# Attention in steps of two, two and one units, three-part sums of squares, and pooling matmuls placed one block later

**Profiler page.** How to read it: one execution, slowest core, us unless ns; L and a number is a source line. 1 busy time by engine, 2 the same in 40 slices (tenths; PEclk the granted TensorE clock), 3 DMA queues, 4 the chain that set the end, 5 groups by cost and what they waited for, 6 DMA issues and landing times.

```text
span 2401.2 us, 32616 instructions; the slowest of 8 cores (2394.0 to 2401.2 us)
## 1 busy us (share of the span) xinstructions
PE 2345.2 (98%) x11104; PEld 1043.3 (43%) x11104; DVE 974.4 (41%) x1542; ACT 875.8 (36%) x1276; POOL 106.6 (4%) x202
## 2 busy tenths in 40 slices
PE   5999999999999999999999999999999999999997
PEld 2444344444444444444444444444444444444443
DVE  2244444533345333453434524345243452424532
ACT  2222535622246222462225622355223552225421
POOL 1000000000000000000000000000000000000000
PEclk9999999999999999999999999999999999999999
DMA  9999798699998999958896576755766445453443
GB/s 181 158 182 188 130 160 136 121 189 190 182 181 155 200 210 196 188 129 214 218 186 166 129 225 188 176 148 154 214 195 173 126 159 168 157 176 108 143 149 122
DMA packets 61615, 406.37 MB, mean 169 GB/s; under 512 B 7184, under 2 KB 7312, under 8 KB 27280
## 3 DMA queue, kind: packets, MB, share of 16 engines
q0 software_dynamic: 28624, 180.99, 46.2%
q1 hardware_dynamic: 32832, 223.30, 27.6%
HBM read 527.56 MB, written 57.67 MB: 244 GB/s over the span
## 4 chain that ended last, share of the span: by engine, by line
PE 89%; DMA 5%; DVE 2%; ACT 2%; issue 1%; DVEq 0%; POOL 0%; SPq 0%; ACTq 0%; POOLq 0%
PE ps L313 24%; PE ps L321 24%; PE ps L342 24%; PE ps L492 4%; PE ps L464 3%; PE ps L377 2%; DMA wr<-wgu 2%; PE ps L451 2%; PE ps L414 2%; DMA wr<-wd 2%; PE ps L400 1%; DMA scratch<-wr 1%; PE ps L270 1%; ACT rr L607 1%; ACT rr L610 1%
## 5 line engine op out<-in xcount | busy, mean ns | idle before, releaser
L313 PE MATMUL ps<-hT,wr 128*128 128x512 bf16 x2800 | 663.4, 380 | 7.9 <-DMA wr<-wgu 6.1
L321 PE MATMUL ps<-hT,wr 128*128 128x512 bf16 x2800 | 662.3, 379 | 0.0
L342 PE MATMUL ps<-hid,wr 128*128 128x512 bf16 x2816 | 639.6, 379 | 3.2 <-DMA wr<-wd 3.1
L722 DVE TENSOR_TENSOR hid<-sg,ps 128x512 bf16<-128x512 f32 x352 | 242.0, 688 | 846.9 <-PE ps L321 774.7
L559 ACT ACTIVATE sg<-ps 128x512 f32<-128x512 f32 x352 | 210.1, 597 | 859.0 <-PE ps L313 858.7
L313 PEld LDWEIGHTS ps<-hT,wr 128*128 128x128 bf16 x2800 | 273.8, 98 | 346.4 <-issue 22.1
L321 PEld LDWEIGHTS ps<-hT,wr 128*128 128x128 bf16 x2800 | 274.1, 98 | 331.2 <-issue 3.3
L342 PEld LDWEIGHTS ps<-hid,wr 128*128 128x128 bf16 x2816 | 273.2, 98 | 320.5 <-issue 12.5
L541 ACT ACTIVATE nsq<-xt 128x512 f32<-128x512 f32 x224 | 140.6, 628 | 285.8 <-DVE xt L781 235.2
L628 ACT ACTIVATE PT<-ps,gd 128x1024 bf16<-128x1024 f32 (+3 forms) x156 | 167.5, 1079 | 120.2 <-DVE ps L861 119.9
L781 DVE SCALAR_TENSOR_TENSOR xt<-ps,xt 128x512 f32<-128x512 f32 x128 | 88.5, 691 | 238.2 <-PE ps L342 237.2
(11 more groups left out here) (74 smaller groups left out, 1005.6 us busy)
## 6 DMA issues: line engine op xcount, KB each, us to landing
wr<-wgu POOLq DMA_DIRECT2D x99, 1024.0 KB, 13.5
wr<-scratch SPq DMA_DIRECT2D x99, 1024.0 KB, 5.4
wr<-wd POOLq DMA_DIRECT2D x69, 704.0 KB, 8.7
wr<-scratch SPq DMA_DIRECT2D x59, 704.0 KB, 4.1
scratch<-wr SPq DMA_DIRECT2D x28, 1024.0 KB, 10.2
wr<-win POOLq DMA_DIRECT2D x18, 1024.0 KB, 14.3
xt<-x SPq DMA_DIRECT2D x7, 2048.0 KB, 17.5
y<-xt SPq DMA_DIRECT2D x7, 2048.0 KB, 15.0
```

The lines of the kernel that those rows point to most:

```text
L313: ins = e.matmul(bank(j % 2), lhsT=w[:, 0, c, lo:lo + 128], rhs=h[:, c, :], start=(c == 0), stop=(c == NDC - 1))
L321: ins = e.matmul(bank(2 + j % 2), lhsT=w[:, 1, c, lo:lo + 128], rhs=h[:, c, :], start=(c == 0), stop=(c == NDC - 1))
L342: ins = e.matmul(bank(dc % 2), lhsT=w[:, fc, :], rhs=hid[:, fc, :], start=(fc == 0), stop=(fc == NFC - 1))
L722: e.tensor_tensor(out=hid[:, j, :], in0=sg[:, j % 2, :], in1=bank(2 + j % 2), op=ALU.mult).then_inc(v_hid, 1)
```

**Old kernel.**

| what | value |
|---|---|
| time, median of 3 runs | 2404.25 us (lowest 2402.36) |
| profiled execution: its time, span of its slowest core | 2402.7 us, 2401.2 us |
| TensorE busy, mean granted clock of that core | 98% of the span, 0.997 |
| VectorE, ScalarE busy | 41%, 36% |
| chain that ended last | PE 89%, DMA 5%, DVE 2%, ACT 2% |
| waits of TensorE: first and last float32 sums (L270) | 18.5 us in 2 |
| waits of TensorE: pooling matmul (L424) for rr of ScalarE | 9.9 us in 8 |
| waits of TensorE: weights from DMA (L313, L342) | 9.2 us in 8 |
| waits of TensorE: weighted sums (L464) for scaled heads (L866, L868) | 2.7 us in 5 |
| 69 down matmuls in a row | 14.89 us from the first's start to the next group's, 0.216 us each |
| residual addition on VectorE (L781) | 0.69 us each |

**Reference program.**

```python
x = x + 0.5 * swiglu_ffn(rmsnorm(x, ffn1_norm), ...)      # x: (8, 4096, 1024) float32, D_FF 2816
x = x + hybrid_mixer(rmsnorm(x, mix_norm), ...)
x = x + 0.5 * swiglu_ffn(rmsnorm(x, ffn2_norm), ...)
x = rmsnorm(x, final_norm)

def hybrid_mixer(h, ...):
    q, k, v, u = split(h @ w_in, 4)                       # 512 columns each
    a = chunked_attention(q, k, v, ...)   # 8 heads of 64, chunks of 64 frames, own + 8 previous chunks
    p = multiscale_pool(u, ...)           # 4 groups of 128: trailing mean minus frame, 128x128 map, scale
    return concatenate([a, p]) @ w_out
```

**Change tried.** Attention units are taken in steps: (0, 1), (2, 3) and, in all tiles but the first, (4), for each pair of heads. A step is a run of down matmuls, then the scores of the next step's units, then the weighted sums of its own. The runs are 7 at the start and then 20, 12 and 8 in turn (18 and 11 in tile 0; 14, 8 and 7 in the last tile); before they were 20, 5, 5, 5, 5 (19, 4, 4, 4; 15, 4, 4, 4, 4). The sum of squares of all norms but four is split by VectorE into three bfloat16 parts, and three bfloat16 matmuls with ones replace the float32 matmul. Each pooling matmul is moved behind the next block of values, and the fourth behind the third of the down matmuls that follow.

```diff
@@ -143,6 +143,12 @@
     landed = {n: 16 * sum(cast[m] == cast[n] for m in range(n % NR, n + 1, NR)) for n in range(len(units))}
+    whole = [st_["norm"] for st_ in plan if st_["kind"] in ("NX", "DT")]
+    def whole_before(q):
+        return sum(norm_no[nm] < q for nm in whole)
     def a_units(i):
         return 16 if i == 0 else 20
@@ -157,18 +163,23 @@
     def pair_end(i, n):
         return n % (a_units(i) // 4) == a_units(i) // 4 - 1
-    def d_groups(i):
-        if i == 0:
-            return [19 if n % 4 == 0 else 4 for n in range(16)] + [8]
-        if i == NT - 1:
-            return [15 if n % 5 == 0 else 4 for n in range(20)] + [8]
-        return [20 if n % 5 == 0 else 5 for n in range(20)] + [16]
-    def chunks_done(i, n):
-        g = d_groups(i)
-        return range(sum(g[:n]) // NFC, sum(g[:n + 1]) // NFC)
+    def steps(i):
+        per = a_units(i) // 4
+        parts = [(0, 1), (2, 3)] if per == 4 else [(0, 1), (2, 3), (4,)]
+        units_ = [tuple(per * hp + u for u in part) for hp in range(4) for part in parts]
+        sizes = {0: (18, 11), NT - 1: (14, 8, 7)}.get(i, (20, 12, 8))
+        out = [(7, units_[0], ())]
+        for k, weigh in enumerate(units_):
+            out.append((sizes[k % len(parts)], units_[k + 1] if k + 1 < len(units_) else (), weigh))
+        out.append(((HELD if i in (0, NT - 1) else 8) * NFC - sum(o[0] for o in out), (), ()))
+        return out
+    def chunks_done(i, k):
+        g = [o[0] for o in steps(i)]
+        return range(sum(g[:k]) // NFC, sum(g[:k + 1]) // NFC)
     with ExitStack() as es:
         E = es.enter_context
...
@@ -264,10 +277,16 @@
         def tensor_program(e):
             def token_sums(nm):
                 q = norm_no[nm]
-                e.wait_ge(v_add, 7 * q + 7)
                 if q >= 1:
                     e.wait_ge(a_nln, q)
-                e.matmul(bank(7), lhsT=onesf[:], rhs=nacc[:, q % 2, :], start=True, stop=True).then_inc(p_sum, 1)
+                if nm in whole:
+                    e.wait_ge(v_add, 7 * q + 7)
+                    e.matmul(bank(7), lhsT=onesf[:], rhs=nacc[:, q % 2, :], start=True, stop=True).then_inc(p_sum, 1)
+                else:
+                    for k in range(3):
+                        e.wait_ge(v_split, 5 * (q - whole_before(q)) + (1, 3, 5)[k])
+                        ins = e.matmul(bank(7), lhsT=onesb[:], rhs=split[:, k, :], start=(k == 0), stop=(k == 2))
+                    ins.then_inc(p_sum, 1)
             def gate_up(s_, st_):
                 g, n0 = gu_no[s_], first_unit[s_]
@@ -416,13 +435,16 @@
                     ins.then_inc(p_v, 1)
                     if ts == 0:
                         head_sums(7)
-                    if ts >= 2:
-                        e.wait_ge(a_pool, 4 * i + ts - 1)
                     else:
-                        e.wait_ge(a_ln, 8 * i + 7 + ts)
-                    e.wait_ge(v_dT, 4 * i + ts + 1)
-                    e.matmul(bank(6 + ts % 2), lhsT=poolw[:, ts, :], rhs=apT[:, 4 + ts, :], start=True,
-                             stop=True).then_inc(p_pool, 1)
+                        pooled(i, ts - 1)
+            def pooled(i, g):
+                if g >= 2:
+                    e.wait_ge(a_pool, 4 * i + g - 1)
+                else:
+                    e.wait_ge(a_ln, 8 * i + 7 + g)
+                e.wait_ge(v_dT, 4 * i + g + 1)
+                e.matmul(bank(6 + g % 2), lhsT=poolw[:, g, :], rhs=apT[:, 4 + g, :], start=True, stop=True).then_inc(p_pool, 1)
             def score_blocks(i, b):
@@ -470,16 +492,15 @@
                 i = st_["a"]
                 e.wait_ge(v_qk, 8 * i + 6)
                 m = 0
-                for n, size in enumerate(d_groups(i)):
-                    for k in range(size):
-                        if n == 0 and k == 6:
-                            scores(i, 0)
-                            scores(i, 1)
+                for k, (size, score, weigh) in enumerate(steps(i)):
+                    for _ in range(size):
+                        if k == 0 and m == 3:
+                            pooled(i, 3)
                         down_mm(s_, m)
                         m += 1
-                    if n + 2 < a_units(i):
-                        scores(i, n + 2)
-                    if n < a_units(i):
+                    for n in score:
+                        scores(i, n)
+                    for n in weigh:
                         weighted(i, n)
             def out_projection(s_, st_):
...
@@ -608,14 +629,19 @@
                                      bias=epsc[:, 0:1]).then_inc(a_ln, 1)
                         e.wait_ge(a_ln, n + 1)
                         e.activation(out=rr[:, r % 2, :], in_=rr[:, r % 2, :], func=AF.Exp, scale=-0.5).then_inc(a_rr, 1)
+                def pooled(g):
+                    e.wait_ge(p_pool, 4 * i + g + 1)
+                    e.activation(out=apT[:, 4 + g, :], in_=bank(6 + g % 2), func=AF.Copy,
+                                 scale=prm[:, PSC + g:PSC + g + 1]).then_inc(a_pool, 1)
                 for ts in range(4):
                     e.wait_ge(p_v, 4 * i + ts + 1)
                     e.activation(out=V[:, 4 * (i % 2) + ts, :, 0:3:2, :],
                                  in_=bank(4 + ts % 2).rearrange("p (a e d) -> p a e d", a=4, e=2),
                                  func=AF.Copy).then_inc(a_v, 1)
-                    e.wait_ge(p_pool, 4 * i + ts + 1)
-                    e.activation(out=apT[:, 4 + ts, :], in_=bank(6 + ts % 2), func=AF.Copy,
-                                 scale=prm[:, PSC + ts:PSC + ts + 1]).then_inc(a_pool, 1)
+                    if ts > 0:
+                        pooled(ts - 1)
+                pooled(3)
             def exp_scores(i, n):
                 hp, b = a_unit(i, n)
...
@@ -696,6 +720,21 @@
                     e.wait_ge(v_add, m)
                 e.tensor_tensor(out=nacc[:, q % 2, :], in0=nacc[:, q % 2, :], in1=nsq[:, m % 2, :],
                                 op=ALU.add).then_inc(v_add, 1)
+                if c == NDC - 1 and nm not in whole:
+                    parts(q)
+            def parts(q):
+                n = 5 * (q - whole_before(q))
+                left = nacc[:, q % 2, :]
+                e.wait_ge(v_add, 7 * q + 7)
+                e.wait_ge(p_sum, q)
+                for k in range(3):
+                    if k > 0:
+                        e.wait_ge(v_split, n + 2 * k - 1)
+                        e.tensor_tensor(out=left, in0=left, in1=split[:, k - 1, :], op=ALU.subtract).then_inc(v_split, 1)
+                        e.wait_ge(v_split, n + 2 * k)
+                    e.tensor_copy(out=split[:, k, :], in_=left).then_inc(v_split, 1)
             def normed(nm, c):
@@ -871,22 +910,21 @@
             def down_attention(s_, st_):
                 i = st_["a"]
                 nm = ("NM" if st_["f"] == 1 else "NF", st_["t"])
-                bias(i, 0)
-                bias(i, 1)
-                late = []
-                for n in range(a_units(i) + 1):
-                    done = list(chunks_done(i, n))
+                late, ended = [], None
+                for k, (_, score, weigh) in enumerate(steps(i)):
+                    done = list(chunks_done(i, k))
                     for dc in done:
                         residual(s_, st_, dc)
-                    if n > 0 and pair_end(i, n - 1):
-                        heads_scaled(i, a_unit(i, n - 1)[0])
-                    if n + 2 < a_units(i):
-                        bias(i, n + 2)
+                    if ended is not None:
+                        heads_scaled(i, ended)
+                    ended = a_unit(i, weigh[-1])[0] if weigh and pair_end(i, weigh[-1]) else None
+                    for n in score:
+                        bias(i, n)
                     for dc in late:
                         add_square(nm, dc)
                     late = [] if st_["hold"] else done
-                    if st_["norm"] is not None and 2 <= n < 10:
-                        normed(st_["norm"], n - 2)
+                    if st_["norm"] is not None and 1 <= k < 9:
+                        normed(st_["norm"], k - 1)
                 for dc in late:
                     add_square(nm, dc)
...
```

More of the change, by code:

```diff
@@ L192, in build_program @@
         nacc = sb("nacc", [128, 2, T], F32)
+        split = sb("split", [128, 3, T], BF16)
+        onesb = sb("onesb", [128, 128], BF16)
         rstd = sb("rstd", [128, 2, T], F32)
@@ L228, in build_program @@
         v_hid, v_res, v_mres = sem("v_hid"), sem("v_res"), sem("v_mres")
-        v_add, v_h = sem("v_add"), sem("v_h")
+        v_add, v_h, v_split = sem("v_add"), sem("v_h"), sem("v_split")
         v_tree, v_dT, v_qk, v_bias, v_o = sem("v_tree"), sem("v_dT"), sem("v_qk"), sem("v_bias"), sem("v_o")
@@ L233, in build_program @@
         bank = lambda b: ps[:, b * 512:(b + 1) * 512]
-        SETUP = 4
+        SETUP = 5
         TREE = (2, 3, 4, 5)
@@ L509, in out_projection @@
                         out_mm(dc, fc, fc == 0, fc == 7)
```

(17 more changed lines are left out.)

**Predicted.** TensorE, busy for 98% of the span, was taken to bound the kernel. The terms 6 + 12 + 2.7 - 7.5 - 1 - 3 - 1 gave about 8 us less: 2396 us, range 2384 to 2404.

**Effect.** Run time stayed within half a per cent, down by 0.23%.

The changed kernel takes 2398.9 us (median of 15 runs; before 2404.49 us in the same sessions). The ratio is 0.9977, with a 95% interval of 0.9968 to 0.9986: 5.6 us less, between 3.4 and 7.7 us. In some executions of either kernel the cores of one die run at a lower granted clock and take some per cent longer; the ratio is of the others. The profiled execution took 2398.4 us with a span of 2396.9 us on its slowest core, core 0, at a mean granted clock of 0.996. The start, the end and a few stages around 600 us that wait for weights make that difference. They sum to between 287 and 295 us on the cores of either kernel.

What follows compares the result with a forecast made beforehand.

Steps and rivals of the forecast that it cites:

- The sums, 6 us forecast: Sums of squares in 28 of 32 norms: 0.21 us saved in each, 6 us; VectorE's five extra steps fit into slack.
- Fewer visits to the scores, 12 us forecast: Attention: a tile visits the 64-row scores 12 times instead of 19, tile 0 8 instead of 15; 12 us less.
- 8.5 us forecast for the heads: Weighted sums wait for heads scaled after the third chunk's residual addition: 7.5 us for six middle tiles, about 1 in tile 0.
- 3 us for the exponentials: Last tile's attention: a run of 14 is too short for the denominators and two exponentials; 3 us more.
- 2.7 us of earlier waits: Such waits in attention in the kernel before, 2.7 us, should go, at least in part.
- All terms of the steps together: Attention: 12 us of fewer visits and 2.7 us of earlier waits, against 7.5, 1 and 3 us of new waits.
- The pooling matmuls, 0 to 2 us more forecast: Pooling: the 9.9 us wait only moves to the third block of values; a fourth pooling matmul adds 0 to 2 us.

**Why the prediction was right.**

The forecast of 2396 us in a range of 2384 to 2404 held: the kernel takes 2398.9 us, 5.6 us less than before (3.4 to 7.7). The range reached up to the time before, so it tests the size of the gain little; the terms of the sum test more. The main cause of the outcome: the shorter sums of squares bring as much as the whole change does. The steps of attention save about 12 us of visits to the scores but lose most of that to waits, and the moved pooling matmuls take back what is left. With the sums changed alone the kernel took 5.3 us less, with the steps changed alone 2.9 us less, and with the pooling matmuls moved alone 4.3 us more; that adds up to 3.9 us less, against 5.6 us for all together, as close as intervals of some 2.5 us each let one see.

**The sums, 6 us forecast.** A float32 matmul with ones held TensorE for 0.86 us, three bfloat16 matmuls for 0.65 us, in 28 norms: 28 x 0.21 = 5.9 us, against 5.3 us measured with this part alone. VectorE's chain of five steps (0.43 us for each cast, 0.69 us for each subtraction) takes 3.1 us. In the changed kernel it ended 0.9 to 16 us before TensorE started the first of the three matmuls, in one of the 28 norms only 0.27 us before, and no trace has a wait of TensorE for the parts. So the steps fit into slack, as forecast, but barely in one place. One wait of 1.2 us for VectorE's gate products, once on core 0 of the changed kernel and on none of the other cores, was not followed up. The Trainium skill (FP8 and Floating Point Precision, TensorE Precision Notes) says that a true float32 product goes four times through the array; the trace agrees, 0.86 us being four matmul times of 0.216 us.

**Fewer visits to the scores, 12 us forecast.** With units taken in steps TensorE goes to the 64-row scores 56 times less. A visit costs about 0.22 us beyond its matmuls, before and after, with one unit or two in the step. In a middle tile there are 7 visits fewer. With the wait for the heads taken away, by scaling them ahead of the residual addition, a middle tile's stage was 1.32 us shorter than before although it also held one pooling matmul more (0.22 us): 1.54 us for 7 visits, as forecast. The Trainium skill (TensorEngine Tiling (Array Packing), Key Properties) says that a change of tiling mode drains TensorE; this agrees with 0.1 us lost on the way to the 64-row scores and 0.1 us on the way back.

**The waits that eat it, 8.5 us forecast for the heads and 3 us for the exponentials, with 2.7 us of earlier waits to go at least in part.** A step's run of 20 down matmuls contains the end of the third chunk, and VectorE's program has that chunk's residual addition ahead of scaling the heads. VectorE stood idle for 2.78 us there while the work that TensorE needed next was behind in its queue. TensorE lost 1.36 us in each of six middle tiles (forecast 1.25), which cancels the 1.5 us of fewer visits. Exchanging the two items on VectorE and nothing else brought 8.9 us and shortened each of these stages by 1.35 us and that of tile 0 by 1.2 (forecast about 1), which shows the cause. In the last tile, where the run is 14, the scores waited 2.5 us for exponentials. Of the earlier waits for scaled heads the last tile's 1.3 us went; in tile 0 1.1 us stayed of 1.6. All terms of the steps together forecast 3.2 us less, and the stages of the kernel with the steps alone add up to 2.7 us less.

**The pooling matmuls, 0 to 2 us more forecast.** The direction was right: the wait of 9.9 us ended with ScalarE, and the next block of values needed ScalarE's copy of the first block 0.15 us before it started in any case. Taking the first wait away uncovered the second one, 13.2 us in 8 tiles, and with the pooling matmuls moved alone P stayed as long as before. The size was too small, and this is the term that was mis-sized: I put it at 1 us in the sum. In the changed kernel it costs 0.22 us in each of eight tiles, 1.7 us, for the fourth pooling matmul, which no longer fits into waiting time, and about 1.7 us more in tile 0 on seven of the eight cores, where TensorE's clock fell after the longer wait. The forecast had no term for the clock. That puts the sum at -5.9 - 2.7 + 1.7 + 1.7 = -5.2 us, with 2.7 us for the steps by the stages of their own trace; measured were 5.6 us, forecast 8.

What stays open is what decides whether the clock falls in tile 0: the wait was the same on every core, and with the pooling matmuls moved alone the clock fell on four of eight. What that adds to the time of the core that ends last can't be told from noise by the runs.

**What to carry to other kernels.**

A wait in the list is worth only what the next wait behind it leaves: before removing it, look up which event the matmul after that one needs and whether that event comes earlier too. When work is regrouped into longer runs, check on every engine what its program has ahead of the result that is wanted soon: an in-order engine that waits for the end of a run holds back what was ready long before, and the remedy can be the exchange of two items. A change that lets several parts gain and lose a few us each is read stage by stage; the stage that was changed most may show no gain at all.

**What the runs showed of the hardware.**

I had not expected the clock to matter in a kernel that keeps TensorE busy for 97% of its span. In tile 0 of the changed kernel TensorE waited 2.02 us ahead of the third block of values, with one pooling matmul between that wait and the block before it. The eight matmuls behind that wait took 2.5 us instead of 1.73, and the next eight 2.4 us. Timeline, and busy time in stretches (us of the stretch, then for each engine busy us and count, granted clock, DMA share and GB/s):

```profile
249.78 2.73 PE L433 MATMUL ps<-wr,hT 128*128 128x512 bf16 x8 [2.02 <-ACT V L639]
252.30 0.63 PE L447 MATMUL ps<-apT,poolw_s 128*128 128x512 bf16 x1
252.73 2.56 PE L433 MATMUL ps<-wr,hT 128*128 128x512 bf16 x8
```

```profile
247.00:249.70 2.70, 0.64 (x3) 0.10 (x1) 1.21 (x3) 2.52 (x6) 0.00 (x0) 1.00 0.97 173
249.70:251.00 1.30, 1.23 (x5) 0.53 (x6) 0.30 (x1) 0.99 (x2) 0.00 (x0) 0.87 0.85 173
251.00:252.30 1.30, 1.30 (x4) 0.44 (x3) 0.00 (x0) 0.00 (x0) 0.00 (x0) 0.50 0.47 99
252.30:254.00 1.70, 1.70 (x5) 0.59 (x4) 0.00 (x0) 1.17 (x2) 0.00 (x0) 0.50 0.08 17
```

The granted clock is 1.00 while the engine is nearly idle, falls to 0.50 (1.2 instead of 2.4 GHz) after it has begun to work again, and is back at 1.00 before 255.3. P of tile 0 became 1.68 us longer by it. Seven of the eight cores show this fall in the changed kernel, four with the pooling matmuls moved alone, and none in the kernel before, with the sums alone or with the steps alone. Core 6 of the changed kernel has the same wait and no fall, its next blocks taking their usual 1.73 us; in the kernel before the same spot had a wait of 1.84 us and then smaller gaps, with the clock at 1.00 throughout. Timeline of core 6 after, and of core 0 before:

```profile
246.89 1.89 PE L433 MATMUL ps<-wr,hT 128*128 128x512 bf16 x8 [2.02 <-ACT V L639]
```

```profile
244.22 0.38 PE L424 MATMUL ps<-apT,poolw_s 128*128 128x512 bf16 x1 [1.84 <-ACT rr L607]
```

So moving a wait without shortening it can still cost time. That it does so by turning two pauses into one longer one is likely but not shown, since the longer pause alone does not decide it.
